# A hybrid attention and recurrence layer on eight cores: the first unit in smaller pieces, squares summed on VectorE, and plain float32 for part of the projections after the mixers

## The chip, the cores and the metric

The kernel runs on the 8 cores of one Trainium2 chip, one program on every core, with no exchange between them. Each core computes 64 of the 512 output tokens. A core has TensorE (matrix products, PE in the profile, with PEld for its weight loads), VectorE (DVE), ScalarE (ACT), GpSimd (POOL), the queue engine SyncE (SP) and 16 DMA engines. The metric is the device time of the slowest core in microseconds (us).

## What is computed

One decoder layer on x of 512 tokens x 1024 channels, all float32. Cut to what matters:

```python
h = rms_norm(x, pre_mix_norm)
proj = h @ w_in                                  # 1024 x 8704
attn_cols, hg_cols, gate_cols = split(proj, [4608, 6656])
y_attn = attention_branch(attn_cols, rel_bias)   # three dilated windows, merged by softmax sums
y_hgrn = hgrn2_branch(hg_cols, lb, hgrn_norm)    # gated linear recurrence, 4 heads
gates = sigmoid(gate_cols).reshape(B, S, 2, D_MODEL)
merged = gates[:, :, 0] * (y_attn @ w_branch_attn) + gates[:, :, 1] * (y_hgrn @ w_branch_hgrn)
x = x + rms_norm(merged @ w_out, post_mix_norm)
h = rms_norm(x, pre_ffn_norm)
x = x + rms_norm(conv_ffn(h, w_up, conv_w, conv_b, w_down), post_ffn_norm)
```

`rms_norm` needs the sum of the squares of every token over its 1024 channels.

## The kernel before, in words

**Units and slots.** All weights are cut into 75 units of 1 MB (128 partitions x 2048 values), in the order of the table `UNITS`: F, I, HQ, K1, Q1, K2, Q2, K0, Q0, V0, OG with two units each (numbers 0 to 21), eight G (22 to 29), four value units V1 and V2 (30 to 33), BH 0, BH 1, BA 0, BA 1 (34 to 37: the projections of the recurrence and of the attention), WO 0, 2, 1, 3 (38 to 41: w_out, two units for each half of the output columns), and then U (w_up, 22 units) with D (w_down, 11 units) between them. SyncE issues one transfer per unit, strictly in that order, into 4 to 11 slots `raw`; before each it waits until the unit that last used the slot is done on TensorE. U 0 and U 1 have slots that come free with the last value unit, U 2 has the slot that comes free with BH 0.

**Split products.** A float32 weight is split into a rounded part `w_hi` (ScalarE, L547) and the rest `w_lo` (VectorE, L710, written over `raw`). The data is split likewise, and `three` (L1014 to L1016) computes hi*hi, lo*hi and hi*lo, three fast products instead of one plain float32 product. Units for which `whole_weights` is true are not split: TensorE multiplies them as plain float32 straight from `raw` (L1156 for odd U units). For each unit n of the loop, `split_ahead(n)` tells up to which unit ScalarE and VectorE split at that point of their own programs, between the other work of that unit; each engine runs its program strictly in order.

**The start.** SyncE issues the transposed input in four transfers of two 128-row tiles, with unit 0 in two halves between them and unit 1 whole behind. ScalarE scales and rounds each x tile (`xw_hi`, L554), VectorE makes the rest (`xw_lo`, L727). TensorE runs unit 0 (F 0) with the output half j outside and the 8 tiles k inside. The squares are made by ScalarE (L560), summed by GpSimd (four tiles, L508 and L509) and by a VectorE reduction (four tiles, L731). `stats` (L1044) turns the sums round on TensorE, GpSimd takes the root, and `broadcast_rstd` (L1055) and VectorE's copy `rstd_b` (L752) spread the factors over the partitions. All of F and K is multiplied by `rstd_b` when it is read from PSUM, first at L814; behind that read stand, on VectorE, four passes of `forget` (scans over the forget gate), then `w_lo` of units 4 and 5. `bias_lines` (L1064) follows the broadcast.

**After the mixers.** BH 0 and BH 1, then BA 0 and BA 1, each 12 products. VectorE gates them into `m_h` (L925) and `m_a` (L936, L937, `merged_ready`). TensorE turns each half of `m_a` (`turn`, L1190), ScalarE and VectorE split the turned halves (L652, L931), WO multiplies them, and after a second norm the U units start. `MERGED_AFTER` says behind which unit each half is turned.

## Time and profile before

| quantity | value |
| --- | --- |
| time, median of 2 runs | 415.55 us (404.62 to 426.49) |
| the profiled execution's own time | 393.84 us |
| its span, slowest core (core 1) | 392.0 us (all cores 383.4 to 392.0) |
| TensorE busy | 352.2 us, 90% of the span |
| VectorE busy | 277.0 us, 71% |
| ScalarE busy | 188.5 us, 48% |
| GpSimd busy | 19.3 us, 5% |
| moved by DMA | 86.95 MB, mean 222 GB/s |
| chain that ended last, by engine | PE 70%, DVE 15%, ACT 7%, DMA 5%, issue 2% |

Times in the trace count from the start of the span of one core, here core 1, the slowest. An engine is busy while an instruction of it runs; the arrow in a row of idle time names what ended it. The granted clock of TensorE is given as a share of 2.4 GHz: 0.50 is 1.2 GHz. A plain float32 product of 128x512 is recorded as two instructions, a split one as one. The chain that ended last is the path on which a saved microsecond can shorten the span.

### The profile page before, as it was taken

The numbers are of one execution on the slowest core, as the hardware profiler recorded it, in microseconds if no ns is written. First come the engines' busy times: TensorE is split into PE (matmuls) and PEld (weight loads), VectorE is DVE, ScalarE is ACT, GpSimd is POOL, SyncE is SP. The second block draws the span as 40 slices with busy tenths as digits, with TensorE's granted clock in tenths as the row PEclk, the third lists the DMA queues.
The fourth block names the chain that finished last, engine by engine and source line by source line (L and its number), as shares of the span: only waits on it lengthen the run. The fifth ranks groups of instructions, "written<-read, shape, count | busy, mean of one in ns | idle before, by whom it ended". The sixth has DMA issues, their size and how long they took to land.

```text
span 392.0 us, 5475 instructions; the slowest of 8 cores (383.4 to 392.0 us)
## 1 busy us (share of the span) xinstructions
PE 352.2 (90%) x2130; PEld 250.1 (64%) x2130; DVE 277.0 (71%) x351; ACT 188.5 (48%) x208; POOL 19.3 (5%) x31
## 2 busy tenths in 40 slices
...
GB/s 161 332 306 8 1 134 202 195 198 107 109 145 71 181 317 342 268 293 295 299 330 227 301 153 115 159 280 335 350 353 290 306 331 342 338 342 325 3 0 27
DMA packets 13305, 86.95 MB, mean 222 GB/s; under 512 B 1768, under 2 KB 1896, under 8 KB 3680
## 3 DMA queue, kind: packets, MB, share of 16 engines
...
q8 instruction: 17, 0.28, 0.3%
...
q14 instruction: 8, 0.07, 0.1%
HBM read 86.31 MB, written 0.28 MB: 221 GB/s over the span
## 4 chain that ended last, share of the span: by engine, by line
PE 70%; DVE 15%; ACT 7%; DMA 5%; issue 2%; SPq 1%; DVEq 0%; ACTq 0%
PE ps L1014 16%; PE ps L1016 15%; PE ps L1015 15%; PE ps L1156 9%; DVE w_lo L710 7%; PE ps L1112 4%; DMA x_raw<-in_xT 3%; ACT w_hi L547 3%; PE ps L1121 2%; DMA raw<-in_stream 2%; PE ps L1180 1%; PE ps L1182 1%; PE ps L1231 1%; PE ps L1190 1%; ACT S L603 1%
## 5 line engine op out<-in xcount | busy, mean ns | idle before, releaser
L710 DVE TENSOR_TENSOR w_lo<-raw,w_hi 128x2048 fp32r<-128x2048 f32 (+1 forms) x60 | 136.5, 2275 | 24.4 <-ACT w_hi L547 22.5
L547 ACT ACTIVATE w_hi<-raw 128x2048 fp32r<-128x2048 f32 x59 | 113.0, 1915 | 30.4 <-PE ps L1016 18.4
L1014 PE MATMUL ps<-xw_hi,w_hi 128*128 128x512 f32 (+1 forms) x128 | 50.8, 397 | 12.9 <-DVE w_lo L722 11.4
L1014 PE MATMUL ps<-w_hi,act_hi 128*66 128x512 f32 x132 | 56.6, 429 | 5.5 <-DVE w_lo L710 3.0
L1016 PE MATMUL ps<-w_hi,act_lo 128*66 128x512 f32 x132 | 54.2, 411 | 0.0
L1015 PE MATMUL ps<-w_lo,act_hi 128*66 128x512 f32 x132 | 53.9, 409 | 0.0
L1015 PE MATMUL ps<-xw_lo,w_hi 128*128 128x512 f32 (+1 forms) x128 | 49.1, 384 | 0.0
L1016 PE MATMUL ps<-xw_hi,w_lo 128*128 128x512 f32 (+1 forms) x128 | 49.0, 383 | 0.0
L1156 PE MATMUL ps<-raw,h_whole 128*66 128x512 f32 x88 | 39.6, 592 | 0.0
L1014 PEld LDWEIGHTS ps<-xw_hi,w_hi 128*128 128x128 f32 x128 | 26.2, 205 | 18.9 <-issue 12.1
L1014 PEld LDWEIGHTS ps<-w_hi,act_hi 128*66 128x66 f32 x132 | 18.9, 143 | 18.6 <-DVE w_lo L710 5.7
L1015 PEld LDWEIGHTS ps<-xw_lo,w_hi 128*128 128x128 f32 x128 | 26.3, 206 | 4.1
L1016 PEld LDWEIGHTS ps<-xw_hi,w_lo 128*128 128x128 f32 x128 | 26.0, 203 | 4.7
L1016 PEld LDWEIGHTS ps<-w_hi,act_lo 128*66 128x66 f32 x132 | 18.8, 142 | 13.4 <-issue 1.8
L1014 PE MATMUL ps<-w_hi,xw_hi 128*128 128x256 f32 (+1 forms) x96 | 27.2, 283 | 0.0
L1016 PE MATMUL ps<-w_hi,xw_lo 128*128 128x256 f32 (+1 forms) x96 | 27.1, 282 | 0.0
L1015 PEld LDWEIGHTS ps<-w_lo,act_hi 128*66 128x66 f32 x132 | 19.0, 144 | 12.6 <-issue 2.9
L1015 PE MATMUL ps<-w_lo,xw_hi 128*128 128x256 f32 (+1 forms) x96 | 27.1, 282 | 0.0
L1156 PEld LDWEIGHTS ps<-raw,h_whole 128*66 128x66 f32 x88 | 11.4, 139 | 19.4 <-issue 19.2
L1180 PE MATMUL ps<-w_lo,a_hl 128*64 128x512 f32 x44 | 20.2, 468 | 3.0 <-DVE a_hl L991 3.0
L819 DVE TENSOR_TENSOR K<-ps,rstd_b 128x512 f32<-128x512 f32 x8 | 8.5, 1064 | 15.0 <-PE ps L1016 14.9
L1112 PE MATMUL ps<-PT,x_tok 128*128 128x136 f32 x128 | 19.0, 298 | 0.0
...
## 6 DMA issues: line engine op xcount, KB each, us to landing
raw<-in_stream SPq DMA_DIRECT2D x74, 1024.0 KB, 9.7
...
table<-lines_scratch POOLq DMA_DIRECT2D x8, 128.0 KB, 7.6
...
```

Source lines behind the costliest of these rows:

```text
L547: tell(act.activation(w_hi[HI[n]][:, :], raw[SLOT[n]][:, :], ACT.Copy), hi_done)
L603: tell(act.activation(S[:, h, :], S[:, h, :], ACT.Exp, bias=low[:, h:h + 1], accum_out=L[:, h:h + 1]), exp_done)
L710: tell(dve.tensor_tensor(w_lo[SLOT[n]][:, cols], raw[SLOT[n]][:, cols], w_hi[HI[n]][:, cols].bitcast(F32), ALU.subtract), lo_done)
L819: tell(dve.tensor_tensor(K12[int(name[1]) - 1][:, 2 * i + j, :, :], residues(ps[:, b, :]), residues(rstd_b[:, :]), ALU.mult), fill_read["d ...
L1014: pe.matmul(dst, w[0], m[0], start=first and i == 0, stop=False)
L1015: pe.matmul(dst, w[0], m[1], start=False, stop=False)
L1016: ins = pe.matmul(dst, w[1], m[0], start=False, stop=last and i == len(pairs) - 1)
L1112: ins = pe.matmul(z_half(m, r // 2)[:, r % 2, :, :], x_tok[:, r, P * tile:P * (tile + 1)], PT12[:, g, :, r, :], start=True, stop=True)
L1121: ins = pe.matmul(head_values(h), raw[SLOT[n]][:, at + HD * h:at + HD * (h + 1)], z[m % 2][:, h, :, :], start=m == 0 and h < 2, stop=False ...
L1156: ins = pe.matmul(ps[0:QN, bank_of(*FILLS[q]), :], h2_whole[:, k, :], raw[SLOT[n]][:, 512 * k:512 * k + 512], start=False, stop=k == 3)
L1180: ins = pe.matmul(ps[0:OWN, 6 + half, :], a[:, 0:OWN], lo, start=False, stop=False, skip_group_check=True)
L1182: ins = pe.matmul(ps[:, 6 + half, :], a, hi, start=False, stop=closes, skip_group_check=True)
```

## The change

**The start.** The input comes in eight transfers of one tile, with four quarter transfers of unit 0 between them, and unit 1 in two halves. ScalarE runs a one-column copy before the data is there, and takes each tile and quarter as it lands; the first half of the squares stands between tiles 5 and 6, the second behind unit 1. VectorE sums the squares by four additions, two of them behind the split of unit 1; GpSimd's two additions and the reduction are gone. TensorE first runs 8 plain float32 products on constants (`WARM_START`), then unit 0 with k outside and j inside. `stats` moves from behind unit 0 into unit 1, broadcast and bias lines from the middle of unit 1 to its end. (`keep_warm` is defined and never called.)

**After the mixers.** The order becomes BH 0, BA 0, BH 1, BA 1. BA 0, BA 1, WO 1 and WO 3 are multiplied as plain float32 (four products a unit), so their splits, those of the attention output and of the second half of `m_a` are gone. The first half of `m_a` is turned behind BH 1, ahead of BA 1. `SPLIT_WITH` names how far the splitting goes at each unit.

```diff
@@ -61,7 +62,7 @@
 VALUES = ("V1", "V2")
 UNITS = [(n, i) for n in ("F", "I", "HQ", "K1", "Q1", "K2", "Q2", "K0", "Q0", "V0", "OG") for i in range(2)]
 UNITS += [("G", i) for i in range(8)] + [(n, i) for n in VALUES for i in range(2)]
-UNITS += [("BH", i) for i in range(2)] + [("BA", i) for i in range(2)]
+UNITS += [(n, i) for i in range(2) for n in ("BH", "BA")]
 UNITS += [("WO", i) for i in (0, 2, 1, 3)]
 DOWN_LAG = 4
...
-HI_AFTER_PAST, HI_AFTER_PV = 22, 39
+HI_AFTER_PAST, HI_AFTER_PV = 22, 44
 EXTRA_HI = {HI_AFTER_PAST: 3, HI_AFTER_PAST + 1: 4, HI_AFTER_PV: 5}
 
 
 def whole_weights(n):
 
-    return UNITS[n][0] in VALUES or UNITS[n][0] == "U" and UNITS[n][1] % 2 == 1
+    return UNITS[n][0] in VALUES + ("BA",) or UNITS[n][0] in ("WO", "U") and UNITS[n][1] % 2 == 1
...
+SPLIT_WITH = {AT["G", 6]: AT["BH", 0], AT["G", 7]: AT["BH", 1], AT["V1", 0]: AT["BH", 1], AT["V1", 1]: AT["WO", 0],
+              AT["V2", 0]: AT["WO", 0], AT["V2", 1]: AT["WO", 2], AT["BH", 0]: AT["WO", 2], AT["BA", 0]: AT["U", 0],
+              AT["BH", 1]: AT["U", 2], AT["BA", 1]: AT["U", 2], AT["WO", 0]: AT["U", 2], AT["WO", 2]: AT["U", 2],
+              AT["WO", 1]: AT["U", 2]}
+
+
 def split_ahead(n):
 
-    if n in (AT["WO", 2], AT["WO", 1]):
-        return AT["U", 1]
+    if n in SPLIT_WITH:
+        return SPLIT_WITH[n]
     if n >= AT["U", 2 * PAIRS - 2] and n < AT["D", PAIRS - 1 - DOWN_LAG]:
         return AT["D", PAIRS - 2]
     if n >= AT["WO", 3]:
         return min(N_UNITS - 1, n + 5)
...
-        ahead = 4
+    ahead = 2 if n < HI_AFTER_PAST - 2 else 3
     return [m for m in range(n + 1, N_UNITS) if not whole_weights(m)][ahead - 1]
 
 
@@ -213,11 +209,17 @@
 TRANSPOSE_AFTER = {AT["OG", 1] + pair: pair for pair in range(HEADS // 2)}
 LATE_BANKS = ((4, 5), (3, 7))
 VALUE_STEPS = [(name, i, k) for name in VALUES for i in range(2) for k in range(4)]
-MERGED_AFTER = {AT["BA", 1]: 0, AT["WO", 0]: 1}
+MERGED_AFTER = {AT["BH", 1]: 0, AT["WO", 0]: 1}
 UP_AFTER = {(AT["U", 2 * u + 2] if u < PAIRS - 1 else AT["D", PAIRS - 1 - DOWN_LAG]): u for u in range(PAIRS)}
-CLOSE = AT["BH", 1]
+CLOSE = AT["BH", 0]
 GELU_AFTER = {n + 1: u for n, u in UP_AFTER.items()}
 DOWN_AFTER = {n + 2: u for n, u in UP_AFTER.items()}
+
+
+STATS_AFTER = (1, 1, 1)
+WARM_START = 8
+PIECES = [(0, slice(512 * i, 512 * i + 512)) for i in range(4)] + [(1, slice(1024 * i, 1024 * i + 1024)) for i in range(2)]
+LAST_PIECE = {0: 3, 1: 5}
 
 
...
-            for i in range(4):
-                ks = slice(2 * i, 2 * i + 2)
-                sp.dma_start(x_raw[:, ks, :], A["xT"][:, ks, :]).then_inc(x_landed[i], 16)
-                if i < 2:
-                    cols = slice(1024 * i, 1024 * i + 1024)
-                    sp.dma_start(raw[0][:, cols], A["stream"][0, :, cols]).then_inc((first_landed, landed[0])[i], 16)
-            load(1)
+            def load_piece(i):
+                n, cols = PIECES[i]
+                done_by = landed[SLOT[n]] if i == LAST_PIECE[n] else piece_landed[i - n]
+                sp.dma_start(raw[SLOT[n]][:, cols], A["stream"][n, :, cols]).then_inc(done_by, 16)
+
+            for k in range(KC):
+                sp.dma_start(x_raw[:, k, :], A["xT"][:, k, :]).then_inc(x_landed[k], 16)
+                if k % 2 == 0:
+                    load_piece(k // 2)
+            load_piece(4)
+            load_piece(5)
...
             act.dma_start(par[:, :], A["params"]).then_inc(par_landed, 16)
+            act.wait_ge(ones_ready, 1)
+            run(act.activation(unused[:, :], ones[:, 0:1], ACT.Copy))
             act.wait_ge(par_landed, 16)
-            for i in range(4):
-                act.wait_ge(x_landed[i], 16)
-                for k in (2 * i, 2 * i + 1):
-                    tell(act.activation(xw_hi[:, k, :], x_raw[:, k, :], ACT.Copy, scale=p("pre")[:, k:k + 1]), x_hi_done)
-                if i < 2:
-                    cols = slice(1024 * i, 1024 * i + 1024)
-                    act.wait_ge((first_landed, landed[0])[i], 16)
-                    tell(act.activation(w_hi[0][:, cols], raw[0][:, cols], ACT.Copy), (first_hi, hi_done)[i])
-            for ks in (slice(0, 4), slice(4, 8)):
-                tell(act.activation(x_sq[:, ks, :], x_raw[:, ks, :], ACT.Square), sq_done)
-            high_part(1)
+            def high_piece(i):
+                n, cols = PIECES[i]
+                last = i == LAST_PIECE[n]
+                act.wait_ge(landed[SLOT[n]] if last else piece_landed[i - n], 16)
+                tell(act.activation(w_hi[HI[n]][:, cols], raw[SLOT[n]][:, cols], ACT.Copy), hi_done if last else piece_hi)
+
+            for k in range(KC):
+                act.wait_ge(x_landed[k], 16)
+                tell(act.activation(xw_hi[:, k, :], x_raw[:, k, :], ACT.Copy, scale=p("pre")[:, k:k + 1]), x_hi_done)
+                if k % 2 == 0:
+                    high_piece(k // 2)
+                if k == 5:
+                    tell(act.activation(x_sq[:, 0:4, :], x_raw[:, 0:4, :], ACT.Square), sq_done)
+            high_piece(4)
+            high_piece(5)
+            tell(act.activation(x_sq[:, 4:8, :], x_raw[:, 4:8, :], ACT.Square), sq_done)
...
-                    tell(act.activation(act_hi[:, 4 * half:4 * half + 4, :], per_query(4 + half, 4), ACT.Copy, scale=0.5), m_hi)
+                    dst = late_whole[:, :, :] if half else act_hi[:, 0:4, :]
+                    tell(act.activation(dst, per_query(4 + half, 4), ACT.Copy, scale=0.5), m_hi)
...
             for k in range(KC):
-                if k == 2:
-                    dve.wait_ge(first_hi, 1)
-                    tell(dve.tensor_tensor(w_lo[0][:, 0:1024], raw[0][:, 0:1024], w_hi[0][:, 0:1024].bitcast(F32),
-                                           ALU.subtract), first_lo)
-                if k == 4:
-                    low_part(0, slice(1024, 2048))
                 dve.wait_ge(x_hi_done, k + 1)
                 tell(dve.scalar_tensor_tensor(xw_lo[:, k, :], x_raw[:, k, :], p("pre")[:, k:k + 1],
                                               xw_hi[:, k, :].bitcast(F32), ALU.mult, ALU.subtract), x_split)
-
+                if k % 2 == 0:
+                    low_piece(k // 2)
+            low_piece(4)
+            dve.wait_ge(sq_done, 1)
+            run(dve.tensor_tensor(x_sq[:, 0:2, :], x_sq[:, 0:2, :], x_sq[:, 2:4, :], ALU.add))
+            low_piece(5)
             dve.wait_ge(sq_done, 2)
-            run(dve.tensor_reduce(x_sum[:, :], x_sq[:, 4:, :].rearrange("p k t -> p t k"), AX_X, ALU.add))
-            dve.wait_ge(four_ready, 1)
-            tell(dve.tensor_tensor(x_sum[:, :], x_sum[:, :], sum_four[:, 0, :], ALU.add), sum_ready)
+            run(dve.tensor_tensor(x_sq[:, 4:6, :], x_sq[:, 4:6, :], x_sq[:, 6:8, :], ALU.add))
+            run(dve.tensor_tensor(x_sq[:, 0:2, :], x_sq[:, 0:2, :], x_sq[:, 4:6, :], ALU.add))
+            tell(dve.tensor_tensor(x_sum[:, :], x_sq[:, 0, :], x_sq[:, 1, :], ALU.add), sum_ready)
...
-                    tell(dve.scalar_tensor_tensor(act_lo[:, ks, :], per_query(4 + half, 4), 0.5, act_hi[:, ks, :].bitcast(F32),
+                if n == AT["BH", 1]:
+                    dve.wait_ge(m_hi, 1)
+                    tell(dve.scalar_tensor_tensor(act_lo[:, 0:4, :], per_query(4, 4), 0.5, act_hi[:, 0:4, :].bitcast(F32),
                                                   ALU.mult, ALU.subtract), m_split)
...
-                if n >= AT["G", 0] and n + 1 not in UP_AFTER and n != AT["BH", 0]:
+                if n >= AT["G", 0] and n + 1 not in UP_AFTER:
...
+            def first_unit():
+
+                pe.wait_ge(ones_ready, 1)
+                pe.wait_ge(q_zero, 3)
+                for _ in range(WARM_START):
+                    pe.matmul(ps[:, 7, :], ones[:, :], qpad[0][:, :, :, :].rearrange("p t r j -> p (t r j)"), start=True, stop=True)
+                for k in range(KC):
+                    pe.wait_ge(x_split, k + 1)
+                    if k % 2 == 0:
+                        pe.wait_ge(lo_done if k == 6 else piece_lo, 1 if k == 6 else k // 2 + 1)
+                    for j in range(2):
+                        ins = three(ps[:, bank_of(0, j), :],
+                                    [(weights(0, KC, k, slice(P * j, P * j + P)), (xw_hi[:, k, :], xw_lo[:, k, :]))],
+                                    first=k == 0, last=k == KC - 1)
+                        if k == KC - 1:
+                            ins.then_inc(unit_done, 1)
+
             def past_unit(n, name):
-                if n:
+                if n != 1:
                     split_weights(n)
                 for j in range(parts_of(n)):
                     bank = bank_of(n, j)
@@ -1080,16 +1105,17 @@
                     else:
                         first = NEAR0 if name == "K0" else 0
                         for k in range(KC):
-                            if n == 0 and j == 0:
-                                pe.wait_ge(x_split, k + 1)
-                                pe.wait_ge(first_lo if k < KC // 2 else lo_done, 1)
+                            if n == 1 and j == 0 and k == 0:
+                                pe.wait_ge(piece_lo, 4)
+                            if n == 1 and j == 0 and k == 4:
+                                split_weights(n)
                             ins = three(ps[:, bank, 0:SEQ - first],
                                         [(weights(n, KC, k, slice(P * j, P * j + P)), (xw_hi[:, k, first:], xw_lo[:, k, first:]))],
                                         first=k == 0, last=k == KC - 1)
+                            if (n, j, k) == STATS_AFTER:
+                                stats()
                     ins.then_inc(unit_done, 1)
-                    if (n, j) == (0, 1):
-                        stats()
-                    if (n, j) == (1, 0):
+                    if (n, j) == (1, 1):
...
                 if name == "BH":
                     pe.wait_ge(yh_split, 1)
                     hi, lo = yh_hi, yh_lo
-                elif name == "BA":
-                    pe.wait_ge(ya_split, 1)
-                    hi, lo, cols = ya_hi, ya_lo, slice(RES - HALO, RES * QJ)
-                elif name == "WO":
-                    pe.wait_ge(m_split, half + 1)
-                elif name == "U" and half:
-
-                    pe.wait_ge(h2_hi, 2)
+                elif whole_weights(n):
+                    if name == "BA":
+                        pe.wait_ge(ya_ready, HH)
+                        src, cols = ya, slice(RES - HALO, QR)
+                    else:
+                        pe.wait_ge(h2_hi if name == "U" else m_hi, 2)
+                        src = late_whole
                     for k in range(4):
-                        ins = pe.matmul(ps[0:QN, bank_of(*FILLS[q]), :], h2_whole[:, k, :], raw[SLOT[n]][:, 512 * k:512 * k + 512],
-                                        start=False, stop=k == 3)
+                        ins = pe.matmul(ps[0:QN, bank_of(*FILLS[q]), :], src[:, k, cols], raw[SLOT[n]][:, 512 * k:512 * k + 512],
+                                        start=name == "BA" and k == 0, stop=k == 3)
                     ins.then_inc(unit_done, 1)
                     return
+                elif name == "WO":
+                    pe.wait_ge(m_split, 1)
...
```

On TensorE, at the program's start, before (`qpad` and `ones` are constants in SBUF, `w_hi_71` is unit 0, `w_hi_72` unit 1, `x_sum` the summed squares):

```order
L1009 UNCONDITIONAL_BRANCH
L1014 MATMUL ps<-xw_hi,w_hi_71 128x512
L1015 MATMUL ps<-xw_lo,w_hi_71 128x512
...
L1016 MATMUL ps<-xw_hi,w_lo_60 128x512
L1044 MATMUL ps<-ones,x_sum 128x2 x4
L1044 MATMUL ps<-ones,x_sum 66x2
L1014 MATMUL ps<-xw_hi,w_hi_72 128x512
```

and in the changed kernel (the three parts of a triple are L1017, L1018, L1019 here):

```order
L1012 UNCONDITIONAL_BRANCH
L1081 MATMUL ps<-qpad_125,ones 128x512 x8
L1017 MATMUL ps<-xw_hi,w_hi_71 128x512
...
L1019 MATMUL ps<-xw_hi,w_lo_61 128x512
L1047 MATMUL ps<-ones,x_sum 128x2 x4
L1047 MATMUL ps<-ones,x_sum 66x2
L1017 MATMUL ps<-xw_hi,w_hi_72 128x512
...
L1058 MATMUL ps<-diag,ones 128x128 x4
L1047 MATMUL ps<-ones,x_sum 128x2 x5
L1067 MATMUL ps<-onehot,rel 8x321
```

Eight plain products stand ahead of everything, and the sums stand inside unit 1 (`w_lo_61`) instead of between the units.

On VectorE, after the last value unit, before (`m_a` with `ps` is the gated projection of the attention, `w_lo_64` and `w_lo_65` are the splits of WO 0 and WO 2, `w_lo_67` of WO 1, `w_lo_68` of WO 3, `w_lo_69` of U 0):

```order
L710 TENSOR_TENSOR w_lo_64<-raw_53,w_hi_72 128x2048
L710 TENSOR_TENSOR w_lo_65<-raw_54,w_hi_76 128x2048
L936 SCALAR_TENSOR_TENSOR m_a<-gate,ps 66x512
L937 TENSOR_TENSOR m_a<-m_a,m_h 66x512
L710 TENSOR_TENSOR w_lo_67<-raw_56,w_hi_73 128x2048
L931 SCALAR_TENSOR_TENSOR act_lo<-ps,act_hi 128x264
L936 SCALAR_TENSOR_TENSOR m_a<-gate,ps 66x512
L937 TENSOR_TENSOR m_a<-m_a,m_h 66x512
L710 TENSOR_TENSOR w_lo_68<-raw_57,w_hi_71 128x2048
```

and in the changed kernel (`w_lo_65` is WO 2, `w_lo_69` is U 0, `w_lo_63` is U 2, in the slot that BH 0 left):

```order
L712 TENSOR_TENSOR w_lo_65<-raw_54,w_hi_75 128x2048
L930 SCALAR_TENSOR_TENSOR m_h<-gate,ps 66x512
L939 SCALAR_TENSOR_TENSOR m_a<-gate,ps 66x512
L940 TENSOR_TENSOR m_a<-m_a,m_h 66x512
L712 TENSOR_TENSOR w_lo_69<-raw_58,w_hi_72 128x2048
L930 SCALAR_TENSOR_TENSOR m_h<-gate,ps 66x512
L934 SCALAR_TENSOR_TENSOR act_lo<-ps,act_hi 128x264
L712 TENSOR_TENSOR w_lo_63<-raw_52,w_hi_76 128x2048
L939 SCALAR_TENSOR_TENSOR m_a<-gate,ps 66x512
L940 TENSOR_TENSOR m_a<-m_a,m_h 66x512
```

The splits of U 0 and U 2 have moved ahead of the second half of `m_a`, where before only splits of WO units stood.

On ScalarE at the same place in the changed kernel (`w_hi_72` from `raw_58` is U 0, `w_hi_76` from `raw_52` is U 2, `late_whole` is the second half of `m_a`):

```order
L544 ACTIVATE w_hi_72<-raw_58 128x2048
L654 ACTIVATE act_hi<-ps 128x264
L544 ACTIVATE w_hi_76<-raw_52 128x2048
L654 ACTIVATE late_whole<-ps 128x264
L657 ACTIVATE junk,ss<-ps 66x512 x2
```

ScalarE, too, rounds U 2 between the two halves of `m_a`.

## Rows read from the trace of the kernel before

**Rows 1.** Waits of TensorE, whole span: line, awaited, us in total, times, longest.

```profile
PE ps L1014 <- DVE w_lo L722: 11.4, 1, 11.4
PE ps L1014 <- DVE w_lo L710: 4.4, 2, 3.0
```

**Rows 2.** Stretches: length, busy (instructions) per engine, granted clock, DMA share, GB/s.

```profile
40.00:50.00 10.00, 10.00 (x36) 7.65 (x34) 9.27 (x20) 3.18 (x3) 0.49 (x1) 0.66 0.00 1
290.00:310.00 20.00, 20.00 (x75) 9.24 (x74) 13.14 (x20) 11.10 (x13) 0.00 (x0) 1.00 0.96 312
```

**Rows 3.** Start, timeline: start us, us, engine, line, operation, [idle before, releaser].

```profile
2.62 0.48 DVE L716 MEMSET qpad<- 128x512 f32 x1 [0.17 <-DVE qpad L716]
5.67 1.28 ACT L554 ACT_TABLE_LOAD   x1 [5.67 <-DMA x_raw<-in_xT]
10.03 1.23 DVE L722 TENSOR_TENSOR w_lo<-raw,w_hi 128x1024 fp32r<-128x1024 f32 x1 [0.71 <-ACT w_hi L558]
17.72 3.87 ACT L560 ACTIVATE x_sq<-x_raw 128x2048 f32<-128x2048 f32 x2
```

**Rows 4.** The chain that ended last at the start: start us, us, what.

```profile
3.61 12.51 DMA x_raw<-in_xT
```

**Rows 5.** Groups by line and form: busy us, mean ns, then idle before.

```profile
L554 ACT ACTIVATE xw_hi<-x_raw,par 128x512 fp32r<-128x512 f32 x8 | 5.8, 722 | 2.4 <-DMA x_raw<-in_xT 2.2
L727 DVE SCALAR_TENSOR_TENSOR xw_lo<-x_raw,par,xw_hi 128x512 fp32r<-128x512 f32 x8 | 6.0, 752 | 3.0 <-ACT xw_hi L554 2.7
L547 ACT ACTIVATE w_hi<-raw 128x2048 fp32r<-128x2048 f32 x59 | 113.0, 1915 | 30.4 <-PE ps L1016 18.4 <-DMA raw<-in_stream 10.6
```

**Rows 6.** TensorE's timeline, units 0 to 4.

```profile
26.48 1.14 PE L1044 MATMUL ps<-ones,x_sum 128*128 128x2 f32 x10 [1.44 <-DVE x_sum L733]
36.29 1.05 PE L1055 MATMUL ps<-diag,ones 128*128 128x128 f32 x8
40.88 0.80 PE L1014 MATMUL ps<-xw_hi,w_hi 128*128 128x512 f32 x1
49.17 0.28 PE L1014 MATMUL ps<-w_hi,xw_hi 128*128 128x256 f32 x1
```

**Rows 7.** The chain: keys turned behind unit 3; plain products of U 1.

```profile
72.36 0.44 PE ps L1218 x4
289.83 3.43 PE ps L1156 x8
```

**Rows 8.** VectorE's timeline: first scaled read, splits of units 4 and 5.

```profile
40.50 1.42 DVE L814 TENSOR_TENSOR HF<-ps,rstd_b 128x512 f32<-128x512 f32 x2
65.95 4.62 DVE L710 TENSOR_TENSOR w_lo<-raw,w_hi 128x2048 fp32r<-128x2048 f32 x2
```

**Rows 9.** TensorE's timeline after the value units.

```profile
250.82 0.45 PE L1014 MATMUL ps<-w_hi,yh_hi 128*66 128x512 f32 x1
256.41 0.39 PE L1014 MATMUL ps<-w_hi,ya_hi 128*66 128x512 f32 x1
259.17 0.39 PE L1014 MATMUL ps<-w_hi,ya_hi 128*66 128x512 f32 x1
266.38 0.66 PE L1014 MATMUL ps<-w_hi,act_hi 128*66 128x512 f32 x1 [2.42 <-DVE act_lo L931]
271.53 0.63 PE L1190 MATMUL ps<-con,m_a 66*128 66x66 f32 x4
280.05 0.39 PE L1016 MATMUL ps<-w_hi,act_lo 128*66 128x512 f32 x1
```

**Rows 10.** SyncE's issues and VectorE's gating after the value units, timeline.

```profile
253.84 5.85 SPq L466 DMA_DIRECT2D raw<-in_stream  x3
262.75 0.69 DVE L937 TENSOR_TENSOR m_a<-m_a,m_h 66x512 f32<-66x512 f32 x1
```

**Rows 11.** DMA, issues of two stretches: KB each, us to landing (253.8 to 254.2; whole span).

```profile
raw<-in_stream SPq DMA_DIRECT2D x1, 1024.0 KB, 15.9
out<-out_sb SPq DMA_DIRECT2D x2, 128.0 KB, 2.4
```

More of the change, by code:

```diff
@@ L48 @@
 QJ = 17
-QT0 = SEQ - RES * QJ
+QR = RES * QJ
+QT0 = SEQ - QR
 NEAR = P + QN
@@ L307, in build @@
         diag = place("diag", [P, 4, P], F32, table_at + 2 * KB)
-        sum_four = place("sum_four", [P, 2, SEQ], F32, table_at + 6 * KB)
         KX = place("KX", [P, HH, 3 * CH], F32, table_at + 6 * KB)
@@ L334, in build @@
         act_lo = place("act_lo", [P, KC, QN], F32R)
-        h2_whole = place("h2_whole", [P, 4, QN])
+        late_whole = place("late_whole", [P, 4, QN])
         sl, th = place("sl", [QN, 512]), place("th", [QN, 512])
@@ L343, in build @@
         zero = place("zero", [P, 1])
+        unused = place("unused", [P, 1])
         lb_a, lb_n, lb_b, hn05 = [place(n, [P, HH]) for n in ("lb_a", "lb_n", "lb_b", "hn05")]
@@ L350, in build @@
         ya = place("ya", [P, HH, RES * QJ])
-        ya_hi, ya_lo = [place(n, [P, HH, RES * QJ], F32R) for n in ("ya_hi", "ya_lo")]
         mx = place("mx", [P, 4, HEADS])
@@ L392, in build @@
         landed = [sem(f"landed{i}") for i in range(N_SLOTS)]
-        x_landed = [sem(f"x_landed{i}") for i in range(4)]
-        first_landed, first_hi = sem("first_landed"), sem("first_hi")
+        x_landed = [sem(f"x_landed{k}") for k in range(KC)]
+        piece_landed = [sem(f"piece_landed{i}") for i in range(4)]
+        piece_hi, piece_lo = sem("piece_hi"), sem("piece_lo")
         par_landed, con_landed, xres_landed, rel_landed, norms_landed = (
```

60 lines of the change are left out of this document (22 added, 38 removed).

## The prediction

> **What bounds the kernel now.** I read the table of the 40 slices first, then the waits of TensorE, then the windows of single stages, the chain, and at last the timelines of the two places that the change touches. TensorE is busy 352.2 of 392.0 us, so 39.8 us at most are to be had from waits, and some more from stretches in which the products run at half clock. The largest wait is at the start: TensorE does nothing for 11.4 us, until the first piece of unit 0 is split; two more waits for a split of VectorE give 4.4 us [rows 1]. From 40 to 50 us TensorE is busy without a gap, but its granted clock is 0.66 on average [rows 2], so part of the lead is lost to clock, not to waiting. In the U and D stage the same view shows 20.00 us busy of 20 at clock 1.00 [rows 2]: nothing changes there, and a delay ahead of it moves the end by as much. So the sum is one of two places: the start, and the stage from the last value unit to the second norm.
>
> Two prices recur. Twelve products of a unit take 259.17 - 256.41 = 2.76 us at full clock, 0.23 each, and 271.53 - 266.38 = 5.15 us, 0.43 each, where the clock is low [rows 9]. Plain products: 3.43 us for eight records, four products of 0.86 [rows 7].
>
> **The start, data side.** The last x tile lands 3.61 + 12.51 = 16.1 us [rows 4]; the bytes are the same, so I leave that. ScalarE then has, ahead of tiles 6 and 7, the first half of the squares (3.87 / 2 = 1.94 us [rows 3]) and the small copies (0.72 us a tile [rows 5], and a quarter of unit 0 of about the same size). 16.1 + 0.72 + 0.64 + 0.72, and 0.75 for VectorE's `xw_lo` [rows 5], is 18.9, or 19.5 with some of the squares in the way. The table load of 1.28 us that stood behind the first landing [rows 3] moves ahead of it: a gain for the first tile only, of no value as long as TensorE still has dummies to do.
>
> **The start, TensorE side.** The 8 dummies wait for the third zeroed `qpad`, which is ready at 2.62 + 0.48 = 3.1 [rows 3]. They are plain: 0.86 us each at full clock, 0.86 x 0.43 / 0.23 = 1.6 at half. I take the low stretch at the start as long as that at 266.38 [rows 9], about 5.1 us, where TensorE also came out of a wait: 3.2 dummies in 5.1 us, 4.8 x 0.86 = 4.1 more, end at 12.4. Bounds: 10.0 (all at full clock) and 3.1 + 8 x 1.6 = 16.0 (all at half). Unit 0 is 48 products, 11.0 us at full clock, and ends at 23.4. Its last tile would be wanted at 12.4 + 42 x 0.23 = 22.1 and is there at 19.5, so TensorE sets this end, not the transfers. Before, unit 0 ended at 26.48 - 1.44 = 25.0 and the sums then ran 1.14 us, with unit 1 behind [rows 6]. Now unit 1 follows at once: 11.0 + 1.14 for the sums inside it, end at 35.5. The additions take the place of a reduction and two passes of GpSimd; they are done well before the end of unit 1, whose split in two pieces (1.23 us a piece [rows 3]) is all that stands with them.
>
> **What of it arrives.** The broadcast now stands behind unit 1, not in its middle. It starts at 35.5 instead of 36.29 [rows 6]: only 0.8 earlier. TensorE has gained much more: it goes from the broadcast to the first product behind the bias lines in 40.88 - 36.29 = 4.6 us, so unit 2 starts near 40.4 instead of 49.17 [rows 6]. But VectorE can read no F before the factors are there. Its first scaled read is 4.2 us behind the broadcast, at 40.50, and behind it stand the passes of `forget` and the splits of units 4 and 5, which start at 65.95 and are done at 68.27 and 70.57 [rows 8]. All of this moves by 0.8 only. TensorE does units 2 and 3 in 72.36 - 49.17 = 23.2 us [rows 6, 7], in which I add 2.8 for the half clock that it now meets there instead of in unit 1 (14 products x 0.2): end at 66.4, key turns 0.44, 66.8. Unit 4 needs its split, 68.27 - 0.8 = 67.5. Before it began at 72.36 + 0.44 = 72.8. **First term: -5.3 us.** With the dummies at their bounds: an end at 10.0 moves the whole chain up by 2.4, -7.7; an end at 16.0 puts the broadcast at 39.1, 2.8 later than before, the split of unit 4 at 71.1, behind TensorE's own 70.1, and leaves -1.7.
>
> **After the mixers.** Removed: the rounding and the rest of four units (1.92 us of ScalarE [rows 5] and 4.62 / 2 = 2.31 of VectorE [rows 8] each) and of the attention output; ScalarE and VectorE are not what ends last there. Added on TensorE: 3.43 - 2.76 = 0.67 us for each of BA 0, BA 1, WO 1 and WO 3, 2.7 in all. The walk, from the end of the value units at 250.82 [rows 9] in the old count: BH 0 to 253.6, BA 0 to 257.0, BH 1 to 259.8, first turn to 260.2, BA 1 to 263.7, WO 0 to 266.4. The wait of 2.42 us ahead of WO 0 [rows 9] is gone, since BA 1 lies between the turn and WO 0. Then comes the second turn, and it needs the second half of `m_a`. VectorE has the split of U 2 ahead of that, by the order printed above. U 2 goes into the slot of BH 0, so its transfer can be issued at 253.84 at the earliest [rows 10], as now; one of 1024 KB issued there lands 15.9 us later [rows 11], at 269.7. Rounding 1.92: 271.6. Rest 2.31: 273.9. Two passes of 0.69 [rows 10] for `m_a`: 275.4. Turn, about 0.5: 275.9. TensorE has then stood for 9 us, and I price WO 2 as the WO 0 of now, which also follows a wait, at 5.15: 281.0. WO 1 and WO 3 at 3.43: 287.9. Before, the last WO product started at 280.05 and ended at 280.4 [rows 9]. **Second term: +7.5 us.** ScalarE's copy of the second turned half lies behind WO 2.
>
> The splits that before stood ahead of `m_a` were of WO units that had long landed; now the same place waits for a transfer. Queued behind that wait are, on VectorE, the second half of `m_a`, and behind it TensorE's turn, WO 2, WO 1, WO 3, the second norm and all U. What lies behind the norm keeps its pace; the queue's transfers are asked for in the same order.
>
> **Sum.** 392.0 - 5.3 + 7.5 = 394.2 of span. The profiled execution's own time is 393.84, 1.84 over its span, so 396.0. The two runs shown are 2.7% and 8.3% above that execution; a measurement at their level would lie higher by the same share, which the upper end of the range has to allow for.
>
> **The rivals.**
>
> *A, the transfer comes in time (faster).* If U 2 lands by 260.8, 7 us behind its issue, then rounding, rest and `m_a` are done at 266.4 and TensorE never stands: 266.8, WO 2 2.76, twice 3.43: 276.5, 3.9 before the 280.4 of now. 392.0 - 5.3 - 3.9 + 1.84 = 384.6. Against it stands the row of 15.9; for it only that the requests ahead may thin out, as U 0 and U 1 have less to wait for.
>
> *A2, it comes half-way.* At 11 us instead of 15.9 the stall is 5 us shorter: 391.
>
> *B, the dummies don't do what they are for.* If all 8 run at half clock, until 16.0, the start gives 1.7 only: 392.0 - 1.7 + 7.5 + 1.84 = 399.6. For it: the stretch of rows 2 shows a low clock in a place where TensorE does not wait at all. Against it: the clock came back after 5.1 us of work at 266.38 [rows 9], and the dummies are work of the same kind.
>
> *C, small transfers pay for their number (slower).* The input and the first two units now come in 14 transfers instead of 7. A transfer of 128 KB alone takes 2.4 us [rows 11]. If the 12 up to the last tile went one behind the other at that price, the last x tile would land at 28.8 instead of 16.1. With 3.4 us of splits and six products behind it unit 0 ends at 33.6, unit 1 12.1 later, and the broadcast comes at 45.7, 9.4 later than now. The split of unit 4 is then done at 77.7, 4.9 behind the 72.8 of now: 392.0 + 4.9 + 7.5 + 1.84 = 406.2. Against it: four transfers of x and two of unit 0, 512 KB each, had landed by 16.1 [rows 4], under 2.7 us each, so small ones can hardly cost as much. The lead shrinks from 1.6 us a transfer on (landing at 18.6) and becomes a loss from 2.0 on.
>
> The Trainium skill bears on this one: DMA: Bandwidth & Descriptors, "Anatomy of one DMA — SWDGE (gpsimd) path", gives about 2.0 us fixed and the bytes at 436 GB/s for each DMA, and its section "Bandwidth" asks for DMAs of 1 MiB or more. By that page, as an estimate, 12 transfers of 256 KB one by one are 12 x 2.6 = 31.2 us, and this change cuts the wrong way. The rows of this kernel don't bear it out for transfers that are in flight together.
>
> **How the numbers follow.** Forecast 0.50 (own range 390 to 402, from -7.7 to -1.7 at the start and a landing between 12 and 18 us), A 0.13, A2 0.12, B 0.18, C 0.07. 386 to 414 leaves out most of A and part of the upper tail of C with a measurement at the level of the runs shown. A time within 2% of before is about what a measurement of this kernel can't tell from no change. In the count of the profiled execution that is 386 to 402: faster is A and a little of A2 (0.16); slower is C, and the part of B in which the transfer takes longer than 16 us too (0.17); the rest is 0.67.
>
> **What would show it.** In the changed kernel's profile: dummies to about 12.4 with the granted clock rising at about 8; unit 0 done at 23 to 24; broadcast at 35 to 36; a wait of under 1 us for the split of unit 4, near 67.5. After the mixers: no wait ahead of WO 0, but one of about 9 us on `m_a` ahead of the second turn, WO 2 at clock 0.50, and on VectorE an idle time for `w_hi` of U 2 just before its rest. The prediction is wrong if that wait is under 4 us, if unit 0 ends after 26, or if units 4 and on wait for VectorE for more than the 4.4 us of now [rows 1].

## Result, and the profile after

The changed kernel takes 411.82 us (median of 11 runs, 403.08 to 413.14); the kernel before, on the same chips, 400.06 us (10 runs, 393.83 to 426.49). In some executions, of any of these kernels, cores in pairs have a lower granted clock through most of the U and D units (0.81 from 290 to 370 us on cores 4 and 5 of both_later, where its other cores have 0.98 to 1.00) and end 10 us or more later; the ratios and means below leave those out, so that merged_first, both_later and both_pairs_5 have no ratio, and that of both_again, every execution of which has such cores, is no comparison. The ratio is 1.0213, 95% interval 1.0133 to 1.0293: slower, though by the interval it stays open whether by more than 2%, where the forecast had 396.0 / 393.84 = 1.0055. The profiled execution has a span of 402.5 us (core 0), where 394.2 was forecast. The median lies in the range of 386 to 414, but the likeliest case's own 390 to 402 doesn't hold the 404.42 us of that execution.

All rows of the changed kernel are of core 0, the slowest, unless said. First the waits of TensorE (line, awaited, us in total, times, longest), to be held against [rows 1]:

```profile
PE ps L1217 <- DVE m_a L940: 9.6, 1, 9.6
PE ps L1147 <- DVE z L917: 5.7, 1, 5.7
PE ps L1017 <- DVE w_lo L712: 4.0, 2, 3.0
PE ps L1081 <- DVE qpad L718: 3.3, 1, 3.3
```

The 11.4 us at the start are gone, only the 3.3 ahead of the first dummy are left. In their place stand two waits: 9.6 us for `m_a`, which the prediction has, and 5.7 us for `z`, which it doesn't.

TensorE's timeline at the start (start us, us, operation, in brackets the idle time before), the counterpart of [rows 6, 7]:

```profile
3.25 9.61 PE L1081 MATMUL ps<-qpad,ones 128*128 128x512 f32 x16 [3.25 <-DVE qpad L718]
30.81 1.07 PE L1047 MATMUL ps<-ones,x_sum 128*128 128x2 f32 x10
35.96 1.05 PE L1058 MATMUL ps<-diag,ones 128*128 128x128 f32 x8
41.09 0.58 PE L1017 MATMUL ps<-w_hi,xw_hi 128*128 128x256 f32 x1
67.96 0.45 PE L1017 MATMUL ps<-w_hi,act_hi 128*66 128x512 f32 x1 [1.06 <-DVE w_lo L712]
```

The eight dummies (16 records) end at 12.3, the broadcast is at 35.96, unit 2 starts at 41.09 and unit 4 at 67.96, after 1.06 us of waiting for its split. The forecast had 12.4, 35.5, 40.4 and 67.5.

The first value unit, TensorE's timeline of the kernel before (core 1):

```profile
222.86 0.69 PE L1121 MATMUL ps<-z,raw 128*64 128x68 f32 x16 [1.90 <-DVE z L910]
```

and of the changed kernel, TensorE, ScalarE and VectorE:

```profile
222.06 1.18 PE L1147 MATMUL ps<-z,raw 128*64 128x68 f32 x16 [5.73 <-DVE z L917]
...
217.08 1.91 ACT L544 ACTIVATE w_hi<-raw 128x2048 fp32r<-128x2048 f32 x1 [4.80 <-DMA raw<-in_stream]
219.02 0.68 ACT L639 ACTIVATE gate<-ps,half_rstd 66x512 f32<-66x512 f32 x1
219.74 1.03 ACT L613 ACTIVATE z<-ps,par 128x272 f32<-128x272 f32 x2
...
219.09 2.29 DVE L712 TENSOR_TENSOR w_lo<-raw,w_hi 128x2048 fp32r<-128x2048 f32 x1 [3.95 <-ACT w_hi L544]
221.42 1.04 DVE L917 TENSOR_SCALAR z<-ps,par 128x272 f32<-128x272 f32 x2
```

TensorE comes to this place 4.6 us earlier than before (222.06 - 5.73 = 216.3, before 222.86 - 1.90 = 221.0) and goes on only 0.8 us earlier. VectorE's `z` waits for nothing but its turn: ahead of it stands the split of BH 1, that waits for ScalarE, which waits for the transfer until 217.08.

After the mixers, VectorE, ScalarE and TensorE of the changed kernel, the counterpart of [rows 9, 10]:

```profile
271.74 2.29 DVE L712 TENSOR_TENSOR w_lo<-raw,w_hi 128x2048 fp32r<-128x2048 f32 x1 [9.64 <-ACT w_hi L544]
274.07 0.68 DVE L939 SCALAR_TENSOR_TENSOR m_a<-gate,ps 66x512 f32<-66x512 f32 x1
274.78 0.69 DVE L940 TENSOR_TENSOR m_a<-m_a,m_h 66x512 f32<-66x512 f32 x1
...
269.73 1.91 ACT L544 ACTIVATE w_hi<-raw 128x2048 fp32r<-128x2048 f32 x1 [9.47 <-DMA raw<-in_stream]
...
275.53 0.70 PE L1217 MATMUL ps<-con,m_a 66*128 66x66 f32 x4 [9.58 <-DVE m_a L940]
291.08 0.46 PE L1217 MATMUL ps<-con,h 66*128 66x66 f32 x4 [2.79 <-DVE h L965]
```

U 2 lands at 269.7, its rounding, its rest and the two passes of `m_a` follow without a gap, and TensorE stands for 9.58 us. The stretches behind that wait (length, then busy us and instructions of PE, PEld, DVE, ACT and POOL, granted clock, DMA share, GB/s):

```profile
275.00:280.00 5.00, 4.47 (x14) 2.69 (x15) 1.69 (x2) 0.39 (x1) 0.00 (x0) 0.50 0.44 154
295.00:300.00 5.00, 5.00 (x13) 2.37 (x12) 2.60 (x3) 2.46 (x3) 0.55 (x1) 0.66 0.52 177
```

WO 2 runs at 1.2 GHz, as priced. U begins at a low clock too, as it did before (below, "Behind the norm").

The cores differ by several us, so the means over cores say more than one core. Start of five events on TensorE, each the mean over all 8 cores' timelines, of this kernel and of the experiments (over 4 or 6 cores where said). The second turn is that of the second half of `m_a`, the turn of h stands behind the second norm, and the last product is the first one behind the D units:

| kernel | unit 2 | BH 0 | second turn | turn of h | last product |
| --- | --- | --- | --- | --- | --- |
| before | 47.9 | 247.4 | 267.9 | 279.5 | 379.0 |
| changed | 40.8 | 249.7 | 272.7 | 287.6 | 389.1 |
| value_later | 40.5 | 245.1 | 267.6 | 282.7 | 384.4 |
| merged_first (4 cores) | 40.7 | 249.6 | 265.0 | 277.9 | 378.5 |
| both_later (6 cores) | 40.8 | 246.0 | 261.6 | 274.6 | 374.2 |
| start_alone (6 cores) | 40.7 | 244.8 | 265.1 | 276.7 | 376.3 |
| proj_alone | 47.7 | 251.6 | 274.3 | 289.2 | 390.6 |
| proj_fixed | 47.7 | 247.7 | 263.2 | 276.0 | 377.1 |
| both_no_dummies | 40.5 | 245.3 | 260.8 | 273.6 | 374.5 |
| both_pairs | 40.8 | 245.6 | 261.1 | 273.9 | 374.4 |

Seven microseconds ahead at unit 2, the changed kernel is 2.3 behind at BH 0, 8.1 at the turn of h and 10.0 at the end.

### The profile page after: what moved, and what is told of

Read it like the earlier page. It is cut to its first block, busy times and chain, and to the rows that moved or that the text cites. A ratio compares the mean times of both kernels' runs of the same rounds, so it can differ in the third digit from the quotient of the medians.

```text
span 402.5 us, 5474 instructions; the slowest of 8 cores (391.9 to 402.5 us)
## 1 busy us (share of the span) xinstructions
PE 362.6 (90%) x2130; PEld 251.3 (62%) x2130; DVE 267.2 (66%) x350; ACT 181.2 (45%) x207; POOL 15.9 (4%) x29
## 4 chain that ended last, share of the span: by engine, by line
PE 62%; DVE 17%; DMA 9%; ACT 6%; issue 2%; SPq 2%; DVEq 0%; ACTq 0%
PE ps L1017 12%; PE ps L1018 12%; PE ps L1019 12%; PE ps L1181 10%; DMA raw<-in_stream 9%; DVE w_lo L712 6%; PE ps L1138 4%; ACT w_hi L544 3%; PE ps L1147 3%; PE ps L1207 2%; PE ps L1209 1%; PE ps L1258 1%; PE ps L1217 1%; SPq L477 1%; DVE suffix L767 1%
## 5 line engine op out<-in xcount | busy, mean ns | idle before, releaser
L712 DVE TENSOR_TENSOR w_lo<-raw,w_hi 128x2048 fp32r<-128x2048 f32 x54 | 123.8, 2292 | 32.7 <-ACT w_hi L544 31.2
L544 ACT ACTIVATE w_hi<-raw 128x2048 fp32r<-128x2048 f32 x54 | 103.4, 1915 | 51.0 <-DMA raw<-in_stream 32.0
L1017 PE MATMUL ps<-w_hi,act_hi 128*66 128x512 f32 x124 | 54.1, 436 | 4.0 <-DVE w_lo L712 4.0
L1018 PE MATMUL ps<-w_lo,act_hi 128*66 128x512 f32 x124 | 51.3, 413 | 0.0
L1019 PE MATMUL ps<-w_hi,act_lo 128*66 128x512 f32 x124 | 51.2, 413 | 0.0
L1017 PE MATMUL ps<-xw_hi,w_hi 128*128 128x512 f32 (+1 forms) x128 | 47.9, 374 | 0.1
L1018 PE MATMUL ps<-xw_lo,w_hi 128*128 128x512 f32 (+1 forms) x128 | 46.9, 367 | 0.0
L1181 PE MATMUL ps<-raw,late_whole 128*66 128x512 f32 x104 | 46.8, 594 | 0.0
L1019 PE MATMUL ps<-xw_hi,w_lo 128*128 128x512 f32 (+1 forms) x128 | 46.8, 366 | 0.0
L1181 PEld LDWEIGHTS ps<-raw,late_whole 128*66 128x66 f32 x104 | 14.0, 142 | 24.1 <-issue 24.1
L1017 PEld LDWEIGHTS ps<-w_hi,act_hi 128*66 128x66 f32 x124 | 17.9, 144 | 16.8 <-DVE w_lo L712 4.5
L1017 PE MATMUL ps<-w_hi,xw_hi 128*128 128x256 f32 (+1 forms) x96 | 28.3, 295 | 0.0
L1019 PE MATMUL ps<-w_hi,xw_lo 128*128 128x256 f32 (+1 forms) x96 | 28.0, 292 | 0.0
L1018 PE MATMUL ps<-w_lo,xw_hi 128*128 128x256 f32 (+1 forms) x96 | 28.0, 292 | 0.0
L1017 PEld LDWEIGHTS ps<-xw_hi,w_hi 128*128 128x128 f32 x128 | 24.6, 192 | 5.0 <-DVE w_lo L712 0.5
L1019 PEld LDWEIGHTS ps<-xw_hi,w_lo 128*128 128x128 f32 x128 | 24.6, 192 | 4.0
L1018 PEld LDWEIGHTS ps<-xw_lo,w_hi 128*128 128x128 f32 x128 | 24.5, 192 | 4.0 <-issue 0.2
L1019 PEld LDWEIGHTS ps<-w_hi,act_lo 128*66 128x66 f32 x124 | 17.9, 145 | 12.9 <-issue 2.2
L1018 PEld LDWEIGHTS ps<-w_lo,act_hi 128*66 128x66 f32 x124 | 17.9, 144 | 12.1 <-issue 3.0
L917 DVE TENSOR_SCALAR z<-ps,par 128x272 f32<-128x272 f32 x16 | 8.0, 501 | 17.8 <-PE ps L1138 17.7
```

The lines of the kernel that those rows point to most:

```text
L544: tell(act.activation(w_hi[HI[n]][:, :], raw[SLOT[n]][:, :], ACT.Copy), hi_done)
L712: tell(dve.tensor_tensor(w_lo[SLOT[n]][:, cols], raw[SLOT[n]][:, cols], w_hi[HI[n]][:, cols].bitcast(F32), ALU.subtract), lo_done)
L917: tell(dve.tensor_scalar(z[m % 2][:, :, 2:4, :].rearrange("p h r j -> p r h j"), z_half(m, 1), p("pre")[:, 4 * half + k:4 * half + k + 1], ...
L1017: pe.matmul(dst, w[0], m[0], start=first and i == 0, stop=False)
L1018: pe.matmul(dst, w[0], m[1], start=False, stop=False)
L1019: ins = pe.matmul(dst, w[1], m[0], start=False, stop=last and i == len(pairs) - 1)
```

## Experiments

Two questions: are the two waits what they look like, a split that stands in an in-order engine's program ahead of urgent work and waits for a transfer; and which of the edits brought each? The rivals: the transfers themselves pace this stretch, so that a wait only moves; or the new start's lead turns into waiting.

**The split of BH 1 behind z.**

```
-SPLIT_WITH = {..., AT["G", 7]: AT["BH", 1], AT["V1", 0]: AT["BH", 1], ...
+SPLIT_WITH = {..., AT["G", 7]: AT["BH", 0], AT["V1", 0]: AT["BH", 1], ...
```

> The changed kernel with one entry of the split table moved: BH 1 is split with unit V1 0 instead of with G 7, so that VectorE's and ScalarE's z passes of V1 0 stand ahead of a split that waits for a transfer. Theory (a wait in an engine's order): the 5.7 us that TensorE waited for z at 216 to 222 shrink to 2 or less, the projections (BH 0) start 4 to 5 us earlier than at 250.3, and since the transfer of U 2 is asked for when BH 0 is done, all behind it moves along: span about 398 instead of 402.5. Rival (the transfers pace this stretch, DMA share 0.9 to 1.0): the wait turns up at the next unit, and BH 0 starts within 1 us of 250.3.

Waits of TensorE on core 0:

```profile
PE ps L1217 <- DVE m_a L940: 7.3, 1, 7.3
PE ps L1147 <- ACT z L613: 2.4, 1, 2.4
```

The wait for z falls from 5.7 to 2.4 us, and BH 0 starts at 245.1 instead of 249.7 in the mean, 4.6 us earlier. The turn of h comes 4.9 earlier, the slowest core of the profile is at 396.5 instead of 402.5. The ratio is 1.0172 (1.0087 to 1.0258), which overlaps the changed kernel's own; that this alone is a gain is shown by the timelines, not by the times. The split of BH 1 ahead of z on VectorE was what had made the wait longer.

The table entry moves less than was expected of it. On ScalarE the rounding of BH 1 still stands ahead of ScalarE's own half of z, since in its program the rounding of a unit stands before the unit's other work; only VectorE's z has nothing of BH 1 ahead of it. ScalarE and VectorE, core 0:

```profile
215.67 1.91 ACT L544 ACTIVATE w_hi<-raw 128x2048 fp32r<-128x2048 f32 x1 [0.68 <-DMA raw<-in_stream]
217.61 1.02 ACT L613 ACTIVATE z<-ps,par 128x272 f32<-128x272 f32 x2
...
214.98 0.50 DVE L917 TENSOR_SCALAR z<-ps,par 128x272 f32<-128x272 f32 x1 [0.46 <-PE ps L1138]
```

What is left of the wait is this rounding, which could not start before 215.67, when its transfer had landed. No run moves it too.

**The split of U 2 behind the second half of m_a.**

```
-              AT["BH", 1]: AT["U", 2], AT["BA", 1]: AT["U", 2], AT["WO", 0]: AT["U", 2], ...
+              AT["BH", 1]: AT["U", 0], AT["BA", 1]: AT["U", 0], AT["WO", 0]: AT["U", 2], ...
```

> The changed kernel with U 2 split with WO 0 instead of with BH 1: the second half of m_a stands ahead of it on VectorE, and its turned copy ahead of it on ScalarE. Theory: the wait of 9.6 us (core 0) or 7.0 (core 1) ahead of the second turn falls under 1 us, WO 2 runs at full clock, the turn of h comes 11 to 13 us earlier (278 to 279 instead of 288 to 291), span about 391. Rival (the transfer of U 2 is what ends last): TensorE then waits as long at U 2, and the span stays at 400 to 402.

VectorE and TensorE, core 0:

```profile
263.17 0.69 DVE L940 TENSOR_TENSOR m_a<-m_a,m_h 66x512 f32<-66x512 f32 x1
270.07 2.29 DVE L712 TENSOR_TENSOR w_lo<-raw,w_hi 128x2048 fp32r<-128x2048 f32 x1 [6.21 <-ACT w_hi L544]
...
264.93 0.41 PE L1217 MATMUL ps<-con,m_a 66*128 66x66 f32 x4
265.14 0.43 PE L1017 MATMUL ps<-w_hi,act_hi 128*66 128x512 f32 x1
277.78 0.47 PE L1217 MATMUL ps<-con,h 66*128 66x66 f32 x4 [2.79 <-DVE h L965]
```

The transfer of U 2 is as late as before (its rest starts at 270.07), but now VectorE waits for it where nothing urgent is behind. The wait ahead of the second turn is gone, WO 2 runs at full clock (its 12 products take 267.95 - 265.14 = 2.8 us, in the changed kernel 281.15 - 275.98 = 5.2), and h is turned at 277.9 in the mean instead of 287.6. The wait does not return at U 2. So the rival of the transfers falls: TensorE has no wait for a split between 262 and 290. The wait for z stays (6.2 us on core 0). Cores 0 to 3 have spans of 386.5 to 388.8, in the changed kernel 399.4 to 402.5.

**Both.**

> Both edits in one kernel. Theory: the two waits are separate, so the gains add: span 386 to 388, 1 to 3% faster than the kernel before. Rival (transfers set the pace behind 130 us): no more than one of the two gains arrives, span 391 or above.

The gains nearly add: BH 0 at 246.0, h turned at 274.6, 13.0 us earlier than in the changed kernel, where the two edits alone give 4.9 and 9.7; spans of 381.7 to 385.7 us on the six cores of the table. The median is 397.75 us beside 395.33.

> both_later once more, in five rounds, since its first comparison has no interval. From the undisturbed cores of that run (h turned at 273.1 to 276.6, before 274.8 to 283.2): span 382 to 386, ratio 0.984 to 0.990, the same as both_pairs within 0.5%, if the number of transfers at the start does not matter.

The same kernel in five more rounds: 399.1 us beside 405.61, ratio 1.0047 (0.9973 to 1.0122). The expected ratio of 0.984 to 0.990 was not seen. In the profiled execution four cores end at 395.6 to 396.3 us, four at 381.0 to 385.4; of these BH 0 is at 245.2 and the turn of h at 273.5. Why every execution of this kernel has cores of the first kind is open. The ratios that bear on it are those of its two variants, below.

**The start alone.** The kernel before with SyncE's small transfers, the dummies, the additions and the moved sums, and nothing of the part after the mixers.

> The kernel before with only the new start (small transfers, dummy products, additions for the squares, sums and broadcast moved); the order BH, BH, BA, BA, the split products and the table of splits stay as before. Theory: unit 2 starts about 8 us earlier, unit 4 about 5, and at z of V1 0 most of that is swallowed by the wait that is there (1.9 us before, then 4 to 6), because the split ahead of z waits for a transfer: 1 to 3 us of span are left. Rival (the lead arrives whole): 5 us of span less than before, ratio 0.987. Second rival (the start gives nothing): 1.00.

Ratio 0.9896 (0.9853 to 0.994): faster by 4.1 us of 395. The theory, that most of the lead goes into a wait of 4 to 6 us for z, fails; on core 1 it is

```profile
PE ps L1158 <- DVE z L924: 2.5, 1, 2.5
```

little more than the 1.9 of before (in the means 2.1 and 1.6). So the lead does not turn into that wait. The rival's ratio, 0.987 with the whole lead of 5 us, lies in the interval; but in the mean the lead is 7.2 us at unit 2, 3.7 at unit 4, 2.6 at BH 0 and 2.8 at the last product, so the 5.3 of the forecast are not there from unit 4 on.

**The projections alone.** The kernel before with the new order, the plain products and the split table, and the old start.

> The kernel before with only the part after the mixers (order BH 0, BA 0, BH 1, BA 1, plain products, split table); the old start stays. Theory (swap and table together): BH 1 is now one transfer later in the stream while its split still stands ahead of z, so the wait for z grows from 1.9 us to 4.5 to 6 even without the new start, and the wait ahead of the second turn is 7 to 10 us: h is turned 10 us later than before, span 400 to 404, ratio 1.02 to 1.035. Rival (the new start's lead is what turns into the longer wait for z): z waits 1.9 to 2.5 us as before, and only the second wait shows, span 398 to 400.

Waits of TensorE on core 1, the slowest:

```profile
PE ps L1003 <- DVE w_lo L715: 11.4, 1, 11.4
PE ps L1180 <- DVE m_a L926: 9.1, 1, 9.1
PE ps L1110 <- DVE z L903: 5.0, 1, 5.0
```

Ratio 1.0334 (1.0301 to 1.0367). The wait for z is 5.0 us with the old start also (4.6 in the mean, 5.3 in the changed kernel): the rival falls. It comes of the new unit order. BA 0 now stands ahead of BH 1 in the stream, so BH 1 lands one unit later, and `SPLIT_WITH` still asks for it with G 7, as the old rule did. On core 1 its rounding starts at 220.41, before at 217.49.

> The same with both table entries moved (BH 1 split with V1 0, U 2 with WO 0), old start. Theory: from BH 0 to the turn of h the stretch is 28.3 to 28.8 us instead of 32.4, so 3.9 us less than before, and z waits as before or less: ratio 0.985 to 0.99. Rival (plain float32 costs more than it saves): 1.00 or above.

The same with both table entries moved: ratio 0.9927 (0.989 to 0.9963), and from BH 0 to the turn of h 276.0 - 247.7 = 28.3 us, where the kernel before has 279.5 - 247.4 = 32.1. The plain float32 products and the new order, which no run separates, gain 3.8 us in this stretch once nothing urgent waits behind the transfers of BH 1 and U 2; two table entries turn that into a loss of 3.3%. The ratio is a little above the 0.985 to 0.99 expected: of the 3.8 us only 2.0 are left at the last product (379.0 - 377.1), as BH 0 comes 0.3 later and the stretch behind the turn of h takes 101.0 us instead of 99.6.

**Dummies and the size of transfers.** Both start from both_later.

```
-WARM_START = 8
+WARM_START = 0
```

> both_later with no dummy products. Unit 0 starts as soon as the first pieces are split, 9.7 us instead of 12.3, but at half clock. If the dummies carry the gain of the start, unit 0 ends 2 to 4 us later than 23.4 to 23.6 and the broadcast comes at 38 or later. If they don't: about 12 products at 0.43 us, then 0.23, gives an end at 23.1, or the last tile (split at 21.1) plus six products, 22.5: end and broadcast within 0.7 us of both_later, span the same within 1 us.

Unit 0 starts at 8.7 us in the mean instead of 11.9; TensorE's rows of core 0:

```profile
9.56 0.77 PE L1017 MATMUL ps<-xw_hi,w_hi 128*128 128x512 f32 x1 [9.56 <-DVE w_lo L725]
34.48 1.05 PE L1058 MATMUL ps<-diag,ones 128*128 128x128 f32 x8
```

The broadcast is at 35.5 in the mean (34.3 to 38.0), with dummies 35.8. Ratio 0.9864 (0.982 to 0.9909). The dummies bring nothing in the mean. The spread over the cores is wider without them (with them 35.0 to 36.4 in both_pairs), in one profile.

```
-                sp.dma_start(x_raw[:, k, :], A["xT"][:, k, :]).then_inc(x_landed[k], 16)
+                if k % 2 == 0:
+                    sp.dma_start(x_raw[:, k:k + 2, :], A["xT"][:, k:k + 2, :]).then_inc(x_landed[k // 2], 16)
...
```

> both_later with x in four transfers of 512 KB, two tiles each, as before; the quarters of unit 0 stay. If small transfers pay for their number, the last x tile lands earlier than at 19.5 and the later units too. If they are what lets unit 0 follow the data, tiles 1, 3 and 5 come later, TensorE waits for them by up to 1 us each; the last tile is wanted at 22 and split at 21 either way. Expected: broadcast within 0.5 us, span within 1 us of both_later.

Broadcast at 35.7, ratio 0.9867 (0.9832 to 0.9903), 389.42 us beside 394.54. At the broadcast pairs or single tiles make no difference. With 5 dummies instead of 8:

> both_pairs with 5 dummies instead of 8. At half clock they end at 3.3 + 5 x 1.6 = 11.3, at full clock at 7.6. If unit 0 is bound by its last tile (split at 21.1, and six products more: 22.5), it ends at 22.5 to 23.1, at most 1 us before both_pairs: ratio 0.984 to 0.989. If fewer dummies lose the clock, broadcast at 37 or later and ratio 0.99 or above.

Its two lowest times are 387.85 and 389.70 us; broadcast at 35.6, last product at 374.0 in the mean of six cores, as with 8. The kernels both_pairs and both_no_dummies are faster than both kernels of this case, against the one before by 1.3% and 1.4%: clear of the noise, under 2%.

## Why the prediction was right or wrong

**The price of the start: right to within 0.7 us on the slowest cores, by 1.8 us too high in the mean.** Dummies, broadcast, unit 2 and unit 4 came where they were forecast (12.4, 35.5, 40.4, 67.5 against 12.3, 36.0, 41.1, 68.0). The lead is cut by VectorE's chain behind the factors, as worked out. But core 1, from whose rows the term of -5.3 came, was among the late ones of the kernel before: its unit 4 starts at 72.6, the others' from 68.2 to 73.3, at 71.3 in the mean of its cores and at 67.8 in the changed kernel, 3.5 earlier. One slow core overstated the term by 1.8 us. The reason given for the dummies fails as well: without them the broadcast is as early. And the sum has a slip: 35.5 + 4.6 is 40.1 for unit 2, not 40.4, without effect, since unit 4 waits for its split.

**What failed: from unit 4 to BH 0 the lead was carried over whole.** The sum walks from the start to "the end of the value units at 250.82 in the old count" with nothing in between. There the changed kernel starts BH 0 at 250.32 on core 0, where 250.82 - 5.3 = 245.5 was implied: 4.8 us lost. The wait for z grew from 1.9 to 5.7 us. In the means a lead of 3.5 us at unit 4 has become a lag of 2.3 at BH 0, 5.9 us lost: 3.7 in the wait (5.3 after 1.6), 1.5 between the start of z and BH 0 (28.5 us instead of 27.0, at a low clock; 27.3 in value_later), the rest ahead of the wait. The prediction reads the table of splits against the landing of transfers for U 2, and not for BH 1, whose place in the stream the same edit had moved; `UNITS` and the entry of G 7 are both in the diff. value_later gives back 4.6 us at BH 0, and proj_alone shows the wait without the new start.

**The stall behind U 2: right in place and mechanism, and in size on the slowest core.** From the start of BH 0 to that of the second turn the forecast is 275.4 - 250.8 = 24.6 us; core 0 has 275.53 - 250.32 = 25.2. The wait is 9.6 us where 9 were forecast, WO 2 runs at half clock, no wait stands ahead of WO 0. It differs by core: 5.1 to 9.6 us, 7.4 in the mean, so that a forecast of 9 was too high for most. merged_first removes all of it.

**Behind the norm: off by 2.3 us.** "What lies behind the norm keeps its pace": from the turn of h to the last product core 1 of before takes 382.98 - 283.24 = 99.74 us, core 0 of the changed kernel 393.13 - 291.08 = 102.05. The table's means give 99.6 and 101.5. The row above, with a granted clock of 0.66, begins 3.9 us behind the turn of h. Core 1 of before has a low clock there too, but less of it:

```profile
287.20:292.20 5.00, 5.00 (x14) 2.21 (x13) 4.19 (x4) 2.42 (x3) 0.55 (x1) 0.81 0.90 370
```

The other place is the last unit. Its eight products take 382.98 - 381.01 = 1.97 us on core 1 of before, and 393.13 - 389.69 = 3.44 on core 0 of the changed kernel:

```profile
381.01 0.52 PE L1180 MATMUL ps<-w_lo,a_hl 128*64 128x512 f32 x1 [0.60 <-DVE a_hl L991]
382.98 2.09 PE L1367 MATMUL ps<-both,con 128*66 128x512 f32 x4
...
389.69 0.66 PE L1207 MATMUL ps<-w_lo,a_hl 128*64 128x512 f32 x1 [1.16 <-DVE a_hl L994]
393.13 2.31 PE L1397 MATMUL ps<-both,con 128*66 128x512 f32 x4
```

So most of the 2.3 us is products at 1.2 GHz. What shifted the clock is open; merged_first and both_pairs lie between (100.6 and 100.5).

**The rivals.** A, with its 384.6: the transfer did not come in time. But its mechanism is what merged_first builds, and its size is confirmed: a stretch that never waits was priced 3.9 us shorter than before, and proj_fixed has 3.8. B, the dummies at half clock: harmless either way, as the data sets the end of unit 0 almost as early. C, small transfers: on core 0 ScalarE waited for the last x tile until 19.5 us, 3.4 after the landing of before [rows 4], where the forecast left the landing as it was. Its rest was done at 21.1 and still in time, since TensorE wants it at 22.

The Trainium skill, DMA: Bandwidth & Descriptors, section "Bandwidth", asks for transfers of 1 MiB or more. At this place the rule doesn't decide between two sizes below that: with x in transfers of 256 KB the broadcast is at 35.8 us (both_later), with 512 KB at 35.7 (both_pairs). The prediction's 31.2 us for 12 transfers one by one, an estimate from the same page's section on the path of GpSimd (here SyncE issues them), did not come either: the last tile was there at 19.5.

Sum on the slowest cores: 402.5 - 394.2 = 8.3 us more than forecast. Of it 4.8 by BH 0; 0.6 to the second turn; 0.3 to the turn of h (15.55 us, forecast 0.5 + 5.15 + 3.43 + 3.43 and a wait of 2.8 as before, 15.3); 2.3 to the last product; 0.3 behind it (402.5 - 393.1 = 9.4, before 392.0 - 383.0 = 9.0, rounded).
